# Four attention gate blocks ahead of the attention, in two pairs with sevenfold products, and one block per attention group

**Profiler page.** How to read it: one execution, slowest core, us unless ns; L and a number is a source line. 1 busy time by engine, 2 the same in 40 slices (tenths; PEclk the granted TensorE clock), 3 DMA queues, 4 the chain that set the end, 5 groups by cost and what they waited for, 6 DMA issues and landing times.

```text
span 1743.6 us, 23455 instructions
## 1 busy us (share of the span) xinstructions
PE 1731.7 (99%) x8000; PEld 1438.6 (83%) x8000; DVE 1314.3 (75%) x1679; ACT 947.6 (54%) x1318; POOL 20.1 (1%) x33
## 2 busy tenths in 40 slices
PE   9999999999999999999999999999999999999997
PEld 7888888888888888888888888888888888888886
DVE  7557786576675656667888888788888988888876
ACT  7545554555565555544555555555555565464553
POOL 0000000000000000000000000000000000000000
PEclk9999999999999999999999999999999999999999
DMA  9657656545455454555656665666466656666674
GB/s 384 241 175 240 207 201 219 182 162 187 157 169 174 164 181 160 176 174 202 221 185 209 206 216 180 215 207 214 171 219 214 208 192 209 217 223 208 218 264 182
DMA packets 98325, 354.59 MB, mean 203 GB/s; under 512 B 10688, under 2 KB 11200, under 8 KB 97472
## 3 DMA queue, kind: packets, MB, share of 16 engines
q1 hardware_dynamic: 94480, 336.96, 56.8%
q10 hardware_dynamic: 3760, 16.52, 2.6%
HBM read 347.67 MB, written 5.77 MB: 203 GB/s over the span
## 4 chain that ended last, share of the span: by engine, by line
PE 99%; DMA 0%; DVE 0%; ACT 0%; DVEq 0%; POOLq 0%; issue 0%; SPq 0%; POOL 0%; ACTq 0%
PE acc_a L728 13%; PE acc_a L730 13%; PE acc_a L729 13%; PE acc_b L728 12%; PE acc_b L730 12%; PE acc_b L729 12%; PE bank_xy L730 3%; PE bank_xy L728 3%; PE bank_xy L729 3%; PE bank_z L730 2%; PE bank_z L728 2%; PE bank_z L729 2%; PE bank_v L730 1%; PE bank_v L729 1%; PE bank_v L728 1%; PE bank_z L1072 1%
## 5 line engine op out<-in xcount | busy, mean ns | idle before, releaser
L1782 DVE TENSOR_TENSOR w_split<-w_raw,w_split 128x1024 fp32r<-128x1024 f32 x495 | 600.0, 1223 | 262.6 <-ACT w_split L1260 252.3
L1260 ACT ACTIVATE w_split<-w_raw 128x1024 fp32r<-128x1024 f32 x494 | 518.5, 1056 | 369.3 <-PE acc_b L730 176.8
L728 PE MATMUL acc_a<-w_split,lhs_hi 128*128 128x512 f32 x968 | 379.4, 392 | 0.0
L730 PE MATMUL acc_a<-w_split,lhs_lo 128*128 128x512 f32 x968 | 377.2, 390 | 0.0
L729 PE MATMUL acc_a<-w_split,lhs_hi 128*128 128x512 f32 x968 | 377.2, 390 | 0.0
L728 PE MATMUL acc_b<-w_split,lhs_hi 128*128 128x512 f32 x890 | 348.4, 391 | 0.0
L730 PE MATMUL acc_b<-w_split,lhs_lo 128*128 128x512 f32 x890 | 346.7, 390 | 0.0
L729 PE MATMUL acc_b<-w_split,lhs_hi 128*128 128x512 f32 x890 | 346.5, 389 | 0.0
L730 PEld LDWEIGHTS acc_a<-w_split,lhs_lo 128*128 128x128 f32 x968 | 181.7, 188 | 38.5
L728 PEld LDWEIGHTS acc_a<-w_split,lhs_hi 128*128 128x128 f32 x968 | 181.8, 188 | 35.4 <-DVE w_split L1782 1.1
L729 PEld LDWEIGHTS acc_a<-w_split,lhs_hi 128*128 128x128 f32 x968 | 181.8, 188 | 33.9
(11 more groups left out here) (457 smaller groups left out, 2159.6 us busy)
## 6 DMA issues: line engine op xcount, KB each, us to landing
w_raw<-in_w_all SPq DMA_DIRECT2D x614, 512.0 KB
m_s_lo<-s_lo_kept ACTq DMA_DIRECT2D x4, 1536.0 KB, 7.2
wide<-in_x SPq DMA_DIRECT2D x8, 512.0 KB, 10.5
xres<-in_x ACTq DMA_DIRECT2D x8, 512.0 KB, 5.4
out_y<-wide SPq DMA_DIRECT2D x8, 512.0 KB, 3.6
gained_x<-in_x_cols_first SPq DMA_DIRECT2D x6, 512.0 KB, 7.7
toe<-in_toe_bias ACTq DMA_DIRECT2D x4, 512.0 KB, 5.1
gain_f<-in_final_norm_gain ACTq DMA_DIRECT2D x1, 2048.0 KB, 10.5
```

The costliest lines, as they stand in the source:

```text
L728: pe.matmul(dst, a[0], b[0], start=start, stop=False)
L730: return pe.matmul(dst, a[1], b[0], start=False, stop=stop)
L1260: act.activation(w_hi[:, cols], w_raw[:, cols], ACT.Copy).then_inc(hi_done, 1)
L1782: dve.tensor_tensor(w_lo[:, cols], w_raw[:, cols], w_hi[:, cols].bitcast(F32), ALU.subtract).then_inc(lo_done, 1)
```

**Timings so far.**

| | before |
|---|---|
| median time | 1745.38 us |
| span of the profiled execution | 1743.6 us |
| TensorE busy | 1731.7 us, 99% |
| VectorE busy | 1314.3 us, 75% |
| ScalarE busy | 947.6 us, 54% |
| DMA | 354.59 MB, mean 203 GB/s |

**Task.**

```python
h = _rmsnorm(x, norm_gain)
proj = h @ w_in
(m_q, m_k, m_v, m_o, m_z, m_i, m_f, a_q, ck, cv, sk, sv, wk, wv, a_gate, a_z) = jnp.split(proj, split_points, axis=-1)
...
o_a = _nsa(a_q, ck, cv, sk, sv, wk, wv, a_gate, ...)
y_a = o_a.astype(f32) * jax.nn.silu(a_z.astype(f32))
mix = jnp.concatenate([y_m, y_a], axis=-1).astype(x.dtype)
x = x + mix @ w_out
```

**Change tried.** The four blocks of `a_z` move ahead of the attention, as two pairs (`az_two`) with six of the 16 quads each in seven products; their tanh and product come at once, and the four gates wait in `wide`. The attention of a group then runs over one block (the projection of the next group's queries, for the last group the first mLSTM keys), its units two slots apart instead of three, the first at slot 4, the last two in the following block. The bias table has two buffers, the loops over groups are unrolled, and the queries and gates are transposed in the accumulator banks that are free.

```diff
-B_KV, B_Q0, B_NSA, B_MLSTM, B_OUT = 0, 6, 7, 15, 30
+B_KV, B_Q0, B_AZ, B_NSA, B_MLSTM, B_OUT = 0, 6, 7, 11, 15, 30
-UNIT0, UNIT_STEP, UNITS = 3, 3, HPG * TT
-MAXIMA = 28
-GATE_T = 30
+QUERIES, UNIT0, UNIT_STEP, UNITS = 2, 4, 2, HPG * TT
+GATE_T, GATE_COLUMNS = 5, 10
+MAXIMA, SPREAD, STABILISERS = 3, 7, 8
+AZ_TWOS = 2
-CONV_V, CONV_KEYS = 1, 23
+CONV_V, CONV_KEYS = 8, 23
+        def az_two(p):
+            a, b = [acc[0][0], acc[0][1], bx, bv], [acc[1][0], acc[1][1], by, bz]
+            own, shared = (b, a) if p % 2 == 0 else (a, b)
+            return Two((B_AZ + 2 * p) * PAIRS + EXTRA, p + 1, (p + 1) * len(SEVEN), len(SEVEN),
+                       interleaved(ORDER), (own[0:2], own[2:4]), shared, (kv_s_hi, kv_s_lo),
+                       (kv_t_hi, kv_t_lo, az_t_raw))
...
# TensorE
+            two(az_two(0), ((acc0_free, B_AZ), (acc1_free, B_AZ), (tr_lo, T_WK + 1)), (),
+                [((kv_own_done, 2), (kv_own_done, 2))] * 2, True)
+            two(az_two(1), ((acc0_free, B_AZ + 2), (acc1_free, B_AZ + 2)), (),
+                [((seven_free, 2), (seven_free, 2))] * 2, True)
...
-                entries = [(1, queries)]
+                start = g * PAIRS
+                entries = []
                 for u in range(UNITS):
-                    entries.append((UNIT0 + UNIT_STEP * u + 3, lambda u=u: weights_t(u)))
+                    entries.append((start + UNIT0 + UNIT_STEP * u + 3, lambda u=u: weights_t(u)))
                 for j, (_, _, u) in enumerate(BATCHES):
-                    entries.append((UNIT0 + UNIT_STEP * u + 4, lambda j=j: values(j)))
-                entries += [(UNIT0 + UNIT_STEP * u, lambda u=u: logits(u)) for u in range(UNITS)]
-                entries.append((GATE_T, gate_t))
+                    entries.append((start + UNIT0 + UNIT_STEP * u + 4, lambda j=j: values(j)))
+                entries += [(start + UNIT0 + UNIT_STEP * u, lambda u=u: logits(u)) for u in range(UNITS)]
+                entries += [(start + QUERIES, queries), (start + GATE_T, gate_t)]
...
-            def group(g):
-                b, pieces = 2 * g + B_NSA, group_pieces(g)
-                for n in range(2):
-                    stream(b + n, 1 - n, {s - n * PAIRS: f for s, f in pieces.items()
-                                          if n * PAIRS <= s < (n + 1) * PAIRS})
-
+            attention = merged(*[group_pieces(g) for g in range(GROUPS)])
             for g in range(GROUPS):
-                group(g)
+                stream(B_NSA + g, 1 - g % 2, by_block(attention, g),
+                       ((gt_done, g), (gt_done, g)) if g else ((seven_free, 3), (seven_free, 3)))
...
-            spread_m()
-            stream(B_MLSTM, 1, {CONV_V: [lambda: conv_columns(0, ((seven_free, 1),))]})
+            stream(B_MLSTM, 1, merged(
+                by_block(attention, GROUPS), {SPREAD: [spread_m], CONV_V: [
+                    lambda: conv_columns(0, ((o_done, GROUPS * len(BATCHES)),))]}),
+                ((gt_done, GROUPS), (gt_done, GROUPS)))
...
# ScalarE
+            two_stream(az_two(0), {26: [lambda: copy_x1(az_two(0), az_into(0)[0][0])]}, az_two(1))
+            two_stream(az_two(1), {1: [lambda: az_tanhs(0)], 4: [lambda: az_tanhs(1)],
+                                   26: [lambda: copy_x1(az_two(1), az_into(1)[0][0]), first_biases]})
...
                 for u in range(UNITS):
-                    s = UNIT0 + UNIT_STEP * u
-                    entries += [(s + 1, lambda u=u: exponentials(u)),
-                                (s + 3, lambda u=u: weights_hi(u))]
+                    entries.append((start + UNIT0 + UNIT_STEP * u + 1, lambda u=u: exponentials(u)))
...
+                for u in range(UNITS):
+                    entries.append((start + UNIT0 + UNIT_STEP * u + 3, lambda u=u: weights_hi(u)))
...
# VectorE
+            two_stream(az_two(0), piece_map(
+                *az_shared_sums(0), (31, lambda: az_own_sums(0, 0))), az_two(1))
+            two_stream(az_two(1), piece_map(
+                (0, lambda: az_own_sums(0, 1)), (2, lambda: az_gates(0)), (5, lambda: az_gates(1)),
+                *az_shared_sums(1), (31, lambda: az_own_sums(1, 0))))
...
                 for u in range(UNITS):
-                    s = UNIT0 + UNIT_STEP * u
+                    s = start + UNIT0 + UNIT_STEP * u
                     entries += [(s + 2, lambda u=u: weights(u)),
                                 (s + 3, lambda u=u: weights_lo(u))]
-                entries += [(UNIT0 + UNIT_STEP * u, lambda u=u: logits(u)) for u in range(UNITS)]
+                entries += [(start + UNIT0 + UNIT_STEP * u, lambda u=u: logits(u)) for u in range(UNITS)]
```

More of the change, by code:

```diff
@@ L299, in hybrid_layer, with az_gate @@
         res = x_nat
+        def az_gate(g):
+            return wide[:, g * TT * BW:(g + 1) * TT * BW].rearrange("p (a c) -> p a c", a=TT)
         cin = [[at(f"cmp_{kind}_{part}", (2 * i + j) * 5.5, CIN, F32R)[:, :]
@@ L313, in hybrid_layer @@
         ebuf = at("ebuf", Z + 4, TT * BW)[:, :].rearrange("p (a c) -> p a c", a=TT)
-        gate_buf = at("gate_buf", Z + 8, TT * BW)[:, :].rearrange("p (a c) -> p a c", a=TT)
-        toe = at("toe", Z + 12, HPG * T)
+        toes = [at(n, Z + o, HPG * T) for n, o in (("toe_0", 12), ("toe_1", 8))]
         v_split = at("v_split", Z + 16, 2 * 2 * TT * BW, F32R)[:, :].rearrange(
@@ L442, in kv_two, with az_into, tanh_of @@
                        (kv_t_hi, kv_t_lo, kv_t_raw))
+        def az_two(p):
[4 more added lines that the diff above has]
+                       (kv_t_hi, kv_t_lo, az_t_raw))
+        def az_into(p):
+            return [[az_gate(2 * p + h)[:, t, :] for t in range(TT)] for h in range(2)]
+        def tanh_of(g):
+            return az_tanh if g < GROUPS - 1 else ebuf
         per_head = len(SEVEN) + FEW_V
         def gates_two(h):
-            return Two(4 * h * PAIRS + M0, 2 * h + 1, per_head * h + len(SEVEN), len(SEVEN),
+            return Two(4 * h * PAIRS + M0, 2 * h + (AZ_TWOS + 1),
+                       per_head * h + (AZ_TWOS + 1) * len(SEVEN), len(SEVEN),
                        gates_in_turn(ORDER_M), (acc[0], acc[1]), [bx, by, bz, bv],
@@ L452, in keys_two @@
         def keys_two(h):
-            return Two(4 * h * PAIRS + (M0 + TWO_STEPS), 2 * h + 2, per_head * h + 2 * len(SEVEN),
-                       FEW_V, keys_first(FEW_V), (acc[0], acc[1]), [bx, by, bz, bv],
+            return Two(4 * h * PAIRS + (M0 + TWO_STEPS), 2 * h + (AZ_TWOS + 2),
+                       per_head * h + (AZ_TWOS + 2) * len(SEVEN), FEW_V, keys_first(FEW_V), (acc[0], acc[1]), [bx, by, bz, bv],
                        (kv_s_hi, m_s_lo), (m_t_hi, m_t_lo, m_t_raw))
@@ L619, in hybrid_layer, with query_banks, query_block, by_block @@
         assert not any(q % RING for q in (KV0, M0, TWO0, TWO_STEPS))
+        def query_banks(g):
+            return acc[g % 2]
+        def query_block(g):
+            return B_NSA + g - 1 if g else B_Q0
+        def by_block(pieces, i):
+            return {s - i * PAIRS: f for s, f in pieces.items()
+                    if i * PAIRS <= s < (i + 1) * PAIRS}
+        def merged(*maps):
+            found = {}
+            for m in maps:
+                for slot, pieces in m.items():
+                    found.setdefault(slot, []).extend(pieces)
+            return found
+        def batches_before(g, u):
+            return g * len(BATCHES) + batch_of(u)
         def loads(w, r):
@@ L1048, in logits @@
                         pe.wait_ge(tr_lo, g + (T_AQ + 1))
-                        if g:
-                            pe.wait_ge(gt_done, g)
-                    else:
+                    if g or u:
                         pe.wait_ge(l_done, g * UNITS + u)
@@ L1065, in weights_t @@
                     pe.wait_ge(p_done, g * UNITS + u + 1)
-                    if u:
+                    if g or u:
                         pe.wait_ge(pt_lo_done, g * UNITS + u)
-                    if batch_of(u):
-                        pe.wait_ge(o_done, g * len(BATCHES) + batch_of(u))
+                    if batches_before(g, u):
+                        pe.wait_ge(o_done, batches_before(g, u))
                     for b in range(2):
@@ L1082, in values @@
                     for i, (b, s) in enumerate(tiles):
-                        passes(bv[:, 0:n], [m[:, b, s, bass.ds(g * P, P)] for m in (v_hi, v_lo)],
+                        passes(bv[:, 0:n], [m[:, b, s, g * P:(g + 1) * P] for m in (v_hi, v_lo)],
                                [m[:, i * n:(i + 1) * n] for m in (pt_hi, pt_lo)], i == 0, False)
-                    pe.matmul(bv[:, 0:n], vc[0:STACKED, bass.ds(g * P, P)],
+                    pe.matmul(bv[:, 0:n], vc[0:STACKED, g * P:(g + 1) * P],
                               pct[0:STACKED, heads[0] * P:heads[0] * P + n], start=False,
@@ L1102, in queries @@
-                    transpose_stage(g + T_AQ, 2 * g + B_Q0)
-                entries = [(1, queries)]
+                    if g == 0:
+                        pe.wait_ge(acc0_free, B_NSA)
```

(135 more changed lines are left out.)

47 lines of the change are left out of this document (18 added, 29 removed).

**Outcome.** Change in run time: +0.34%.

The changed kernel takes 1751.14 us (median of 6, 1750.72 to 1751.57), the kernel before 1745.36 us in the same comparison: a ratio of 1.0034 with a 95% interval of 1.0023 to 1.0046. It is slower by 5.8 us, where 6.7 us less than before had been forecast.

A forecast was written before the change was run, and what follows sets the result against it. The prediction took TensorE to bound the kernel where the change acts. From 1745.4 us it took 8.2 us for removed matmuls and added 1.5 us of waits: 1738.7 us, range 1736.6 to 1744.5.

The forecast's parts named there:

- The step that failed: On TensorE outside the gate blocks and attention: everything else, such as logits, transposes and values, was claimed to stay.
- the shorter convolution lead: Before the first mLSTM gates: perhaps one TensorE wait, within the 1 to 2 us of waits expected in total.
- Removing 36 matmuls of 0.2267 us: Gate blocks on TensorE: two pairs, six quads, three passes, one product less each; 8.2 us saved, all on the path.
- The fit of the denser attention: Attention group of one block: VectorE needs about 45 us against TensorE's about 58.4 us, so it still fits.
- the size of its waits: TensorE's waits with the denser attention: 1 to 2 us in total, entered in the sum as 1.5 us.
- the loop between ScalarE and VectorE: Attention, the tighter limit: 7.5 us for a unit with two tiles, shorter with one, cushioned by three prepared weight pairs.
- 58.4: TensorE's time for an attention group with one block: about 58.4 us, or 7.3 us for each of eight units.
- the 1.5 us of the sum: Term added to the kernel's time for TensorE's waits, expected at 1 to 2 us in total.
- The way to a slower time that was named: Attention: handovers lengthen the ScalarE-VectorE loop to 8.2 us for all 32 units, adding 29 us, giving 1766 us; slower: 0.10.

**Why the prediction was wrong.**

- **The main cause of the slower time is a halt of VectorE for instructions, in code that the change doesn't touch.** VectorE's instructions come in packets of 8 KB on queue 14: ten (0.08 MB) from 950 to 1300 us before and after, none with VectorE's loop moved by 40 instructions. The attention's loop on VectorE was unrolled and its pieces of work changed, so the loop over the mLSTM heads behind it begins at another place in VectorE's instruction stream. An estimate from the halts, the second of which comes two operations after the first, is that it begins a few instructions ahead of the end of such a piece. At each of the two turns of the loop VectorE now halts twice: at the first turn 2.83 us after the branch, much as before (2.87 us), and 2.96 us more two operations later. TensorE then waits 2.35 us for the low part of the weights (2.15 us at the second turn), and runs 3.4 us at a granted clock of 0.50. Heads 1 and 2 take 177.1 and 176.7 us instead of 172.6 and 172.8: 8.4 us. With 40 idle VectorE instructions ahead of the loop the changed kernel took 1744.3 us instead of 1751.1; with 128, which by the estimate below leave its place in the piece as it was, 1751.7 us. The kernel before, with its loop moved by 12 instructions, went from 1745.1 to 1749.0 us.
- **The step that failed** is the one that held all else on TensorE unchanged and summed only over the gate blocks and the attention, with a wait "perhaps" at the shorter convolution lead. There was no wait there: the last matmuls before head 0, and head 0 itself (172.59 us against 172.54), run as before. No term stood for code behind the change whose place in the instruction stream moves; it measured 8.4 us. The trace of before showed the warning: VectorE's halt of 2.87 us at the turn of the loop, named "issue", which TensorE didn't feel.
- **Removing 36 matmuls of 0.2267 us was right.** The gate blocks run without a wait at 0.2267 us a matmul, and 8.2 us are saved.
- **The fit of the denser attention was right, the size of its waits was not.** VectorE was busy 45.5 us of a group (45 forecast), and the loop between ScalarE and VectorE, put at 7.5 us for a unit, kept TensorE's pace of 7.3 us. But a group took 59.8 us instead of 58.4, and up to the first mLSTM scores 8.2 - 2.7 = 5.5 us were given back where 1 to 2 us were forecast. Most of it is order on ScalarE, which the sum had no term for: the copy of finished outputs stood behind exponentials that waited for VectorE's maxima, and TensorE waited 0.7 us for it in each group. With the copies first the span fell by 4.2 us, and 1.3 us remain. That is about the 1.5 us of the sum, but those stood for waits, and TensorE's trace shows hardly any there; what the 1.3 us are stays open.
- **The way to a slower time that was named**, the loop of ScalarE and VectorE stretched to 8.2 us for 29 us, did not happen. The kernel became slower by another way. With both the 40 idle VectorE instructions and the copies first, the kernel took 1739.0 us against 1738.7 us forecast, so these two terms account for the miss.

**What to carry to other kernels.**

Where a change adds or removes instructions ahead of a loop, compare the turns of that loop in the two traces, even if its code is the same: a halt named "issue" after a branch (2.83 us here), and instruction packets in the DMA view (ten here), show whether the loop is fetched anew, and a few idle instructions ahead of it tell place from cause. Where an engine runs its pieces in program order, as each does here, the work that another engine waits for belongs ahead of the work that waits itself; for ScalarE's copies that was worth 4.2 us. When a stage is packed denser, check the order within each slot, not only the busy time.

**What the runs showed of the hardware.**

- VectorE's loop of 310 instructions (all that the trace records from one branch back to the next) was fetched anew at both turns in the kernel before and in the changed one (10 packets of 8 KB from 950 to 1300 us, five a turn), and not at all once it began 40 instructions further on. Estimated from 8 KB a packet and 72 us between packets in the loop (1045.8 and 1117.6 us of before, at 310 instructions in 172.6 us: 129 instructions), a piece is some 128 instructions; 128 more instructions ahead of the loop made one packet more, 40 instead of 39, and left both halts (3.09 and 2.96 us). The 310 instructions then touch three pieces or four, by where they begin; whether that decides if the loop is fetched anew was not tried.
- The fetches of 16 KB on queue 8, 0 before and 18 after in that stretch, are not what cost the 8.4 us: with 19 of them the kernel took 1744.3 us. Whether they cost a little was not tried; in that run TensorE idles 0.24 us at "issue" ahead of head 2's scores (1132.49), which the kernel before doesn't. They are probably TensorE's, an estimate: from 200.82 to 927.03 us of the changed kernel 27 of them (0.44 MB) came while TensorE ran 3410 matmuls and 3409 weight loads, 253 instructions for each 16 KB, where VectorE's estimate is 129 for 8 KB. That its loop moved as VectorE's did was not tried.
- After waits of 2.35 and 2.15 us TensorE's granted clock fell from 1.00 to 0.50, for 3.4 us each time. After a wait of 1.5 us at the same product it stayed at 1.00. With half of 2 x 3.4 us lost, this is 3.4 of the 8.4 us.
- The page can name a releaser that had long been done: the second halt (2.96 us) was put down to a split of ScalarE that had ended 3.5 us earlier, and was a fetch. With the loop moved by 40 instructions the same line, with 2.92 us and the same releaser, was a true wait, for a split that ended at 964.93, 0.03 us ahead. ScalarE's own timeline tells the two apart.
